# Two chained transformer blocks on one core: the streamed operands begin at another place in SBUF

## The chip, the cores and the metric

One core of a Trainium2 chip runs the whole program as one launch. The metric is the device time of one execution in microseconds (us); lower is better. Instruction durations are in nanoseconds (ns) where so marked.

## The reference, cut to what matters

Input is one sequence of 256 tokens with width 1024, in float32. Two blocks follow one another:

```python
h = h + 0.5 * swiglu_ffn(rmsnorm(h), ffn1_w_in, ffn1_w_out)      # 1024 -> 2 x 2816 -> 1024
u = rmsnorm(h) @ w_mix_in                                        # 1024 -> 3592
y = concat(short_conv_mixer(u), gated_deltanet_mixer(u))
h = h + y @ w_mix_out
h = h + 0.5 * swiglu_ffn(rmsnorm(h), ffn2_w_in, ffn2_w_out)
x = rmsnorm(h)
...
mod = silu(c) @ w_ada + b_ada                                    # scales and shifts of block 2
y = token_mixer(rms_norm(x) * (1 + scale1) + shift1)             # GLU + 31-tap conv, and MLA attention
x = x + gate1 * rms_norm(y)
h = rms_norm(x) * (1 + scale2) + shift2
x = x + gate2 * rms_norm(square(relu(h @ w_mlp_in)) @ w_mlp_out) # 1024 -> 4096 -> 1024
```

Nearly all arithmetic is products of 256 tokens with large weight matrices that come from HBM once.

## The kernel before, in words

**Slabs.** All weights come as slabs of 1 MB, 128 partitions by 2048 floats. Three buffers, each with three slots (`SLOTS`), hold them: `raw` (as loaded by SP's DMA queue), `wh` (ScalarE's rounding of `raw` to the fp32r format, `cast` L799 and `cast_in_loop` L805) and `wl` (VectorE's rest `raw - wh`, `sub` L1291 and `sub_in_loop` L1296). A slab's order is fixed by `slab_plan`; slab s takes slot s modulo 3.

**Split operands.** The activations are split in the same way: `xh` and `xl`, `yh` and `yl` hold 8 tiles of 128 x 256 floats each, `fh` and `fl` hold 2 such tiles of a feed-forward's inner half. Each product is three TensorE matmuls: high by high, high by low, low by high. The order is `(h, x), (h, y), (l, x)`.

**Who streams.** In `wide` (L2006) and `deep` (L2050) a 128 x 128 piece of `wh` or `wl` is the stationary operand, loaded by its own weight load, and a 256-column tile of x, y or f is the moving operand that streams through. A slab is 48 such pairs. `wide` is used with x in the first feed-forward, the first mixer, the GLU, the gates, the conv output and the MLP's first product; with y in the second feed-forward, the attention output and `w_out`. `deep` always streams `fh` and `fl`. In each feed-forward's loop a turn is: `wide` for a gate slab, `wide` for an up slab, `deep` for a down slab, then four one-column matmuls (`modulate`, L2098). L2154 is the last down slab, and L2416 and L2430 are three smaller slabs of the attention. In `row_products` (L2058) and at L2447 the roles are swapped: a piece of f, x or y is stationary and 512 columns of `wh` or `wl` stream.

**Where buffers lie.** `sb` allocates a buffer behind the one before it, in the order of the program. The sizes per partition give each buffer's start. In bytes modulo 512, with `con` beginning at 16512:

```
buffer     start mod 512    start minus wh's start, mod 512
wh, wl         192                0
xh, xl         192                0
fh, fl         128              448
yh, yl         256               64
```

Inside a buffer every 128 x 128 piece of weights begins a multiple of 512 bytes, and every moving tile a multiple of 1024 bytes, after the buffer's start. So a pair's distance modulo 512 is that of the two buffers in all its matmuls, whatever the slot.

`work1` holds the first block's buffers and is given back; `yh`, `yl` and `work2` are laid over it.

Of the kernel before, what the change touches and what calls it, by code (L numbers as in the profile page):

```python
# [8 lines left out]
F32 = mybir.dt.float32  # L9
F32R = mybir.dt.float32r  # L10
BF16 = mybir.dt.bfloat16
# [5 lines left out]
P = 128  # L17
# [51 lines left out]
N_CONST_FIRST = C["swap"]  # L69
N_CONST_BOTH = C["upper"]  # L70
LINE = 16


def whole_lines(n):

    return (n + LINE - 1) // LINE * LINE

# [200 lines left out]
def two_blocks(nc, a):  # L278
    with ExitStack() as ctx:
        def sem(name):  # L280
            return ctx.enter_context(nc.semaphore(name))

        def sb(name, shape, dt=F32, where=ctx):
            return where.enter_context(nc.sbuf_tensor(name, shape, dt))


        con = sb("con", [P, CON_FLOATS])
        raw = sb("raw", [P, SLOTS, SLAB])
        wh = sb("wh", [P, SLOTS, SLAB], F32R)
        wl = sb("wl", [P, SLOTS, SLAB], F32R)  # L290
        resid = sb("resid", [P, KT, T])
        xh = sb("xh", [P, KT, T], F32R)
        xl = sb("xl", [P, KT, T], F32R)
# [4 lines left out]
        mods = sb("mods", [P, 4, KT])  # L298
        c_act = sb("c_act", [P, LINE])[:, 0:KT]
        rstd = sb("rstd", [P, T])  # L300
        std = sb("std", [P, T])
        zero = sb("zero", [1, 512], BF16)
        fh = sb("fh", [P, 2, T], F32R)
        fl = sb("fl", [P, 2, T], F32R)
        hid = sb("hid", [P, 4, 2 * T])
        a_log = sb("a_log", [4, LINE])[:, 0:2]
        g_cum = sb("g_cum", [4, T])
        beta_row = sb("beta_row", [4, T])
        att_col = sb("att_col", [P, 16])

        with ExitStack() as first:
            work1 = sb("work1", [P, 17600], where=first)
        yh = sb("yh", [P, KT, T], F32R)
        yl = sb("yl", [P, KT, T], F32R)
        work2 = sb("work2", [P, 13552])
# [2327 lines left out]
```

## Time and profile before

| | |
|---|---|
| median of 3 runs | 1024.08 us (1023.53 to 1026.0) |
| the profiled execution's own time | 1023.69 us |
| its span in the trace | 1021.9 us |
| TensorE matmul busy | 1005.5 us (98%) |
| VectorE, ScalarE, GpSimd busy | 802.7 us (79%), 502.8 us (49%), 504.9 us (49%) |
| HBM traffic | 186.58 MB read, 184 GB/s over the span |
| granted TensorE clock | 0.9995 of full speed |

The span runs from the first to the last instruction in the trace; 1.8 us of the execution's own time lie outside of it. Busy time of TensorE is the union of matmuls that overlap: a matmul's record lasts some 280 ns, and the next begins some 115 ns after it. So the pace of a stretch is read from the starts of its matmuls and not from their durations.

### The profile page before, as it was taken

How to read it: one execution, taken by the hardware profiler on the slowest of the kernel's cores; microseconds unless marked ns; L12 is line 12 of the kernel's file. 1: busy time of each engine (PE TensorE's matmuls, PEld its weight loads, DVE VectorE, ACT ScalarE, POOL GpSimd, SP SyncE). 2: the span in 40 equal slices, each digit the busy share in tenths (PEclk: the TensorE clock that was granted, in tenths of full speed). 3: DMA queues.
4: the chain of work that ended last, by engine and by line, in shares of the span. 5: the costliest groups of instructions: out<-in, count | busy, mean ns of one | idle time of the engine just before them, and what ended most of it. 6: DMA issues, size and time to landing. Idle time of an engine off the chain costs nothing.

```text
span 1021.9 us, 19068 instructions
## 1 busy us (share of the span) xinstructions
PE 1005.5 (98%) x7777; PEld 962.6 (94%) x7777; DVE 802.7 (79%) x801; ACT 502.8 (49%) x590; POOL 504.9 (49%) x294
## 2 busy tenths in 40 slices
PE   9999999999999999999999999999989999999997
PEld 7999999998999999999999999998989979999996
DVE  5788767799985579878877859998988787768764
ACT  6343433477532464434343756667567454343432
POOL 4576757510033017657677789998940104314400
PEclk9999999999999999999999999999999999999999
DMA  8968677656240267576777365582236527675641
GB/s 265 333 208 273 217 256 237 207 143 188 87 162 1 83 207 237 189 266 218 243 250 246 90 214 166 122 245 83 84 101 222 172 62 236 229 235 185 218 152 42
DMA packets 165997, 188.33 MB, mean 184 GB/s; under 512 B 10574, under 2 KB 155548, under 8 KB 165820
## 3 DMA queue, kind: packets, MB, share of 16 engines
q1 hardware_dynamic: 165580, 186.13, 56.7%
q0 software_dynamic: 192, 1.36, 0.5%
q8 instruction: 35, 0.57, 0.2%
q10 hardware_dynamic: 176, 0.15, 0.1%
q14 instruction: 14, 0.11, 0.0%
HBM read 186.58 MB, written 1.05 MB: 184 GB/s over the span
## 4 chain that ended last, share of the span: by engine, by line
PE 88%; POOL 4%; DVE 4%; ACT 2%; issue 1%; DMA 0%; ACTq 0%; DVEq 0%; POOLq 0%
PE ps L2006 55%; PE ps L2050 11%; PE ps L2058 9%; PE ps L2283 2%; POOL work L768 2%; PE ps L2229 2%; POOL con L765 2%; PE ps L2416 1%; PE ps L2154 1%; PE ps L2098 1%; ACT wh L799 1%; DVE wl L1291 1%; POOL work L761 1%; PE ps L2017 1%; PE ps L2430 1%
## 5 line engine op out<-in xcount | busy, mean ns | idle before, releaser
L2006 PE MATMUL ps<-xh,wh 128*128 128x256 f32 x1208 | 345.6, 286 | 2.6 <-DVE xl L1640 0.9
L2006 PE MATMUL ps<-xl,wh 128*128 128x256 f32 x1208 | 341.8, 283 | 0.0
L2006 PE MATMUL ps<-xh,wl 128*128 128x256 f32 x1208 | 341.7, 283 | 0.0
L1296 DVE TENSOR_TENSOR wl<-raw,wh 128x2048 fp32r<-128x2048 f32 x78 | 244.1, 3129 | 54.0 <-ACT wh L805 54.0
L2006 PEld LDWEIGHTS ps<-xh,wh 128*128 128x128 f32 x1208 | 231.1, 191 | 7.0 <-issue 5.0
L2006 PEld LDWEIGHTS ps<-xl,wh 128*128 128x128 f32 x1208 | 231.3, 191 | 0.5
L2006 PEld LDWEIGHTS ps<-xh,wl 128*128 128x128 f32 x1208 | 231.2, 191 | 0.0
L805 ACT ACTIVATE wh<-raw 128x2048 fp32r<-128x2048 f32 x78 | 149.0, 1911 | 141.4 <-PE ps L2006 141.4
L1291 DVE TENSOR_TENSOR wl<-raw,wh 128x2048 fp32r<-128x2048 f32 (+1 forms) x72 | 177.0, 2465 | 33.9 <-ACT wh L799 33.2
L659 POOL TENSOR_TENSOR ada_raw<-ada_raw,c_act 128x2048 f32<-128x2048 f32 x24 | 90.3, 3764 | 209.8 <-DMA ada_raw<-in_w_ada 204.7
L799 ACT ACTIVATE wh<-raw 128x2048 fp32r<-128x2048 f32 (+1 forms) x74 | 138.9, 1882 | 65.6 <-PE ps L2006 51.8
L2006 PE MATMUL ps<-yh,wh 128*128 128x256 f32 x480 | 136.1, 284 | 1.7 <-DVE work L1811 1.7
L2006 PE MATMUL ps<-yh,wl 128*128 128x256 f32 x480 | 134.0, 279 | 0.0
L2006 PE MATMUL ps<-yl,wh 128*128 128x256 f32 x480 | 134.0, 279 | 0.0
L2006 PEld LDWEIGHTS ps<-yh,wh 128*128 128x128 f32 x480 | 90.1, 188 | 2.6 <-DVE work L1811 2.1
L662 POOL TENSOR_TENSOR ada_raw<-ada_raw 128x1024 f32<-128x1024 f32 x24 | 89.8, 3742 | 1.9
L2006 PEld LDWEIGHTS ps<-yh,wl 128*128 128x128 f32 x480 | 90.2, 188 | 0.0
L2006 PEld LDWEIGHTS ps<-yl,wh 128*128 128x128 f32 x480 | 89.9, 187 | 0.1
L2050 PE MATMUL ps<-fh,wh 128*128 128x256 f32 x320 | 89.2, 279 | 0.0
L2050 PE MATMUL ps<-fl,wh 128*128 128x256 f32 x320 | 89.2, 279 | 0.0
L2050 PE MATMUL ps<-fh,wl 128*128 128x256 f32 x320 | 89.2, 279 | 0.0
L692 POOL TENSOR_TENSOR work<-work 128x256 f32<-128x256 f32 x13 | 12.7, 977 | 128.2 <-ACT work L822 69.6
(415 smaller groups left out, 1859.2 us busy)
## 6 DMA issues: line engine op xcount, KB each, us to landing
raw<-in_ffn_w_in SPq DMA_DIRECT2D x43, 1024.0 KB, 7.3
ada_raw<-in_w_ada SPq DMA_DIRECT2D x24, 1024.0 KB, 5.0
raw<-in_ffn_w_out SPq DMA_DIRECT2D x22, 1024.0 KB, 4.9
raw<-in_w_in SPq DMA_DIRECT2D x18, 1024.0 KB, 5.4
raw<-in_w_mlp_in SPq DMA_DIRECT2D x16, 1024.0 KB, 5.6
raw<-in_w_mlp_out SPq DMA_DIRECT2D x16, 1024.0 KB, 4.9
raw<-in_w_mix_in SPq DMA_DIRECT2D x14, 1024.0 KB, 5.3
raw<-in_w_mix_out SPq DMA_DIRECT2D x4, 1024.0 KB, 5.2
```

The costliest lines, as they stand in the source:

```text
L659: pool.tensor_tensor(ada_raw[:, :, :], ada_raw[:, :, :], c_act[:, :].unsqueeze(2).to_broadcast([P, KT, 256]), ALU.mult).then_inc(S("ada_pa ...
L662: pool.tensor_tensor(flat[:, 0:1024], flat[:, 0:1024], flat[:, 1024:2048], ALU.add).then_inc(S("ada_part"), 1)
L765: ins = pool.tensor_scalar(tap_own[:, n, :], upad[:, t, k:k + T], tap(k, t), 0.0, ALU.mult, ALU.add)
L768: ins = pool.tensor_tensor(sums, sums, tap_own, ALU.add)
L799: act.activation(wh[:, s % SLOTS, 0:n], raw[:, s % SLOTS, 0:n], ACT.Copy).then_inc(high_done, 1)
L805: act.activation(wh[:, s % SLOTS, :], raw[:, s % SLOTS, :], ACT.Copy).then_inc(high_done, 1)
L1291: dve.tensor_tensor(wl[:, s % SLOTS, 0:n], raw[:, s % SLOTS, 0:n], wh[:, s % SLOTS, 0:n].bitcast(F32), ALU.subtract).then_inc(low_done, 1)
L1296: dve.tensor_tensor(wl[:, s % SLOTS, :], raw[:, s % SLOTS, :], wh[:, s % SLOTS, :].bitcast(F32), ALU.subtract).then_inc(low_done, 1)
L2006: mm = pe.matmul(bank[:, m * T:(m + 1) * T], w[:, k, m * P:(m + 1) * P], r[:, k, :], start=(m == 0 and k == 0 and j == 0), stop=(k == KT - ...
L2050: mm = pe.matmul(ps[m // 2][:, (m % 2) * T:(m % 2 + 1) * T], w[:, k, m * P:(m + 1) * P], r[:, k, :], start=False, stop=False, skip_group_c ...
L2058: mm = pe.matmul(ps[n][:, :], r[:, k, tk * P:(tk + 1) * P], w[:, k, half * 512:(half + 1) * 512], start=False, stop=stop, skip_group_check ...
L2229: mm = pe.matmul(unit(bank, u % 4), lhs(u), rhs(u), start=(u % 4 == 0), stop=True, skip_group_check=True)
```

## The change

Eight buffers get a fixed home modulo 512 bytes: `wh` and `wl` begin at 0, and `xh`, `xl`, `fh`, `fl`, `yh` and `yl` at 448. Ahead of a buffer that would begin elsewhere `sb` allocates a filler that nothing reads or writes. `next_byte` follows the allocation, and is set back where `work1` is given back. No instruction is added, removed or reordered. Fillers are 320 bytes ahead of `wh`, 448 ahead of `xh`, 64 ahead of `fh` and 384 ahead of `yh`; all that lies behind them moves along.

```diff
@@ -69,6 +69,9 @@
 N_CONST_FIRST = C["swap"]
 N_CONST_BOTH = C["upper"]
 LINE = 16
+TURN = 512
+HOMES = {"wh": 0, "wl": 0, "xh": 448, "xl": 448, "fh": 448, "fl": 448, "yh": 448, "yl": 448}
+FIRST_BYTE = 16512
 
 
 def whole_lines(n):
@@ -280,7 +283,15 @@
         def sem(name):
             return ctx.enter_context(nc.semaphore(name))
 
+        next_byte = [FIRST_BYTE]
+
         def sb(name, shape, dt=F32, where=ctx):
+            if name in HOMES:
+                fill = (HOMES[name] - next_byte[0]) % TURN
+                if fill:
+                    next_byte[0] += fill
+                    where.enter_context(nc.sbuf_tensor("before_" + name, [P, fill // 4], F32))
+            next_byte[0] += math.prod(shape[1:]) * (2 if dt == BF16 else 4)
             return where.enter_context(nc.sbuf_tensor(name, shape, dt))
 
 
@@ -308,8 +319,10 @@
         beta_row = sb("beta_row", [4, T])
         att_col = sb("att_col", [P, 16])
 
+        work_byte = next_byte[0]
         with ExitStack() as first:
             work1 = sb("work1", [P, 17600], where=first)
+        next_byte[0] = work_byte
         yh = sb("yh", [P, KT, T], F32R)
         yl = sb("yl", [P, KT, T], F32R)
         work2 = sb("work2", [P, 13552])
```

After it the distance from the weights, modulo 512, is 448 for all of x, y and f.

## Rows read from the trace of the kernel before

**Rows 1.** The page: span, and busy time of each engine.

```profile
span 1021.9 us, 19068 instructions
PE 1005.5 (98%) x7777; PEld 962.6 (94%) x7777; DVE 802.7 (79%) x801; ACT 502.8 (49%) x590; POOL 504.9 (49%) x294
```

**Rows 2.** The page: the chain that ended last, shares by engine and line.

```profile
PE 88%; POOL 4%; DVE 4%; ACT 2%; issue 1%; DMA 0%; ACTq 0%; DVEq 0%; POOLq 0%
PE ps L2006 55%; PE ps L2050 11%; PE ps L2058 9%; PE ps L2283 2%; POOL work L768 2%; PE ps L2229 2%; POOL con L765 2%; PE ps L2416 1%; PE ps L2154 1%; PE ps L2098 1%; ACT wh L799 1%; DVE wl L1291 1%; POOL work L761 1%; PE ps L2017 1%; PE ps L2430 1%
```

**Rows 3.** The chain in order of time: start, length (us), what, matmuls.

```profile
62.58 11.61 PE ps L2006 x96
74.19 5.46 PE ps L2050 x48
...
418.40 5.65 PE ps L2050 x48
...
576.56 69.44 PE ps L2006 x576
```

**Rows 4.** The page's groups: line, tiles, count, busy us, mean ns.

```profile
L2006 PE MATMUL ps<-xh,wh 128*128 128x256 f32 x1208 | 345.6, 286 | 2.6 <-DVE xl L1640 0.9
...
L2006 PE MATMUL ps<-yh,wh 128*128 128x256 f32 x480 | 136.1, 284 | 1.7 <-DVE work L1811 1.7
...
L2050 PE MATMUL ps<-fh,wh 128*128 128x256 f32 x320 | 89.2, 279 | 0.0
```

**Rows 5.** Timeline of TensorE, 256 moving columns: start, length (us), line, tiles.

```profile
60.03 0.28 PE L2050 MATMUL ps<-fh,wh 128*128 128x256 f32 x1
...
61.73 0.28 PE L2050 MATMUL ps<-fh,wh 128*128 128x256 f32 x1
...
64.31 0.28 PE L2006 MATMUL ps<-xh,wh 128*128 128x256 f32 x1
...
68.99 0.28 PE L2006 MATMUL ps<-xh,wh 128*128 128x256 f32 x1
...
401.89 0.28 PE L2050 MATMUL ps<-fh,wh 128*128 128x256 f32 x1
...
406.13 0.28 PE L2050 MATMUL ps<-fh,wh 128*128 128x256 f32 x1
...
408.00 0.28 PE L2006 MATMUL ps<-yh,wh 128*128 128x256 f32 x1
...
415.42 0.28 PE L2006 MATMUL ps<-yh,wh 128*128 128x256 f32 x1
```

**Rows 6.** Timeline of TensorE where the first feed-forward's `deep` begins.

```profile
108.73 0.28 PE L2006 MATMUL ps<-xh,wl 128*128 128x256 f32 x1
...
109.33 0.28 PE L2050 MATMUL ps<-fl,wh 128*128 128x256 f32 x1
```

**Rows 7.** Timeline of TensorE, roles swapped, 512 moving columns.

```profile
681.36 0.40 PE L2447 MATMUL ps<-wl,yh 128*128 128x512 f32 x1
...
685.56 0.40 PE L2447 MATMUL ps<-wl,yh 128*128 128x512 f32 x1
...
855.09 0.39 PE L2058 MATMUL ps<-wl,fh 128*128 128x512 f32 x1
...
859.89 0.39 PE L2058 MATMUL ps<-wl,fh 128*128 128x512 f32 x1
...
1010.86 0.40 PE L2058 MATMUL ps<-wl,xh 128*128 128x512 f32 x1
...
1015.63 0.39 PE L2058 MATMUL ps<-wl,xh 128*128 128x512 f32 x1
```

**Rows 8.** Stretches: length, busy of PE, PEld, DVE, ACT, POOL; clock, DMA, GB/s.

```profile
62.19:79.60 17.41, 17.41 (x151) 17.41 (x150) 14.99 (x7) 6.91 (x5) 12.25 (x4) 1.00 0.71 234
214.50:244.00 29.50, 29.50 (x244) 29.24 (x244) 27.70 (x40) 19.54 (x25) 0.00 (x0) 1.00 0.62 180
646.00:660.00 14.00, 14.00 (x109) 13.69 (x109) 13.86 (x15) 8.45 (x14) 13.22 (x13) 1.00 0.57 131
```

## The prediction

> **What bounds the kernel now.** I read the page first: TensorE is busy for 98% of the span, VectorE for 79% [rows 1]. The chain of what ended last says the same in another way: 88% of the span is TensorE's own work, 55% of it at L2006 and 11% at L2050; GpSimd and VectorE hold 4% each [rows 2]. So the time is a count of matmuls times their pace. Then I read the chain in order of time, which gives the pace of whole slabs, and there the surprise is: in the first feed-forward 96 matmuls of `wide` take 11.61 us and 48 of `deep` take 5.46 us, that is 120.9 and 113.8 ns each, with equal shapes [rows 3, 4]. In the second feed-forward the same `deep` takes 5.65 us, 117.7 ns each [rows 3]. Last I took the timeline and divided the time between two starts, well inside a stretch, by the matmuls between them [rows 5]:
>
> - x streams past the weights (distance 0): 39 starts in 4.68 us, 120.0 ns
> - y streams (distance 64): 63 starts in 7.42 us, 117.8 ns
> - f streams in the first feed-forward (distance 448): 15 starts in 1.70 us, 113.3 ns
> - f streams in the second feed-forward (distance 448 too): 36 starts in 4.24 us, 117.8 ns
>
> [...] The last line of the list is the one to keep in mind: one and the same distance runs at two paces.
>
> [...]
>
> [...]
>
> **The change part by part.** *Fillers.* They issue nothing: no instruction, DMA or wait is added or moved, on any queue. Cost 0.
>
> *x from distance 0 to 448.* L2006 has 3 x 1208 = 3624 such matmuls [rows 4]. Not all set the end: L2006 with x at 120.0 and y at 117.8 ns comes to 3624 x 0.1200 + 1440 x 0.1178 = 604.5 us, and the chain holds 55% of 1021.9 = 562 us of it [rows 1, 2, 4], so 0.93 of what a matmul gives is kept. Where the pace goes is not known; the two values seen at distance 448 bound it. At 113.3 ns: 6.7 ns x 3624 x 0.93 = 22.6 us less. At 117.8 ns: 2.2 ns x 3624 x 0.93 = 7.4 us less.
>
> *y from 64 to 448.* 3 x 480 = 1440 matmuls [rows 4]. At 113.3 ns 4.5 ns x 1440 x 0.93 = 6.0 us less; at 117.8 ns nothing.
>
> *f stays at 448.* Its 960 matmuls (3 x 320) are half at 113.3 and half at 117.8 ns now, all in the chain: at those paces 480 of each come to 111 us, and 11% of the span is 112 us [rows 2]. What runs ahead of them changes. All fast: 4.5 ns x 480 = 2.2 us less. All slow: 2.2 us more.
>
> *Swapped roles.* At L2058 the distance stays. At L2447 y goes from 64 to 448, where f has 228.6 instead of 233.3 ns: 24 x 4.7 ns = 0.1 us, left out. The smaller uses of x and y at other lines (L2154, L2416, L2430) would add under 1 us and are left out too.
>
> *Other engines.* VectorE, ScalarE and GpSimd read the moved buffers with the same instructions; I take 0. What can eat a gain is VectorE where it is nearly full. In the first feed-forward it is busy for 14.99 of 17.41 us per turn; at 113.3 ns the turn's 96 x-matmuls give back 0.64 us and 16.77 are left, which still covers it. In the first mixer it has 27.70 of 29.50 us, and 240 matmuls would give back 1.6, leaving 27.9; from 646 to 660 us it has 13.86 of 14.00 and the gain there (up to 0.64 us) is lost [rows 8]. Over such places I take 1.5 us off the largest gain and 0.7 us off half of it. What is late next there is `wl`, which TensorE waits for before a slab.
>
> **Which pace?** Four facts. Inside a slab the weights' address runs through 8 KB and the pace doesn't change, so more than the distance modulo 512 would have to act through something else than higher address bits. Where `deep` follows x it begins at x's 120.0 ns (five starts in 0.60 us) and only then drops to 113.3 [rows 5, 6]. Where it follows y, at 117.8 ns, it stays at 117.8 for the slab [rows 5]. So at distance 448 both paces hold themselves, and what ran before selects one. After the change no stream runs at distance 0, and each stage comes into its pace from a pause or from the one-column matmuls, which these rows don't show for 448. The stages (two feed-forward loops, the first mixer, the GLU and gates, the MLP) are few and long. I have no reason to give them all the same pace, so I forecast half and half: x gains (6.7 + 2.2) / 2 = 4.45 ns, 4.45 x 3624 x 0.93 = 15.0 us; y gains 2.25 ns, 3.0 us; f as now, 0; VectorE takes 0.7 back. Sum 17.3 us. Against the profiled execution's own 1023.69 us (1.8 us more than its span) that is 1006.4 us; the median of the runs shown lies 0.4 us higher, within what runs differ by. I say **1006 us**.
>
> **The rivals.**
>
> - *All fast.* The distance alone decides, and the slow second `deep` was only y's legacy. 22.6 + 6.0 + 2.2 - 1.5 = 29.3 us less: 994 us. For it: the slow pace at 448 has been seen only behind y. Against it: it held for 48 matmuls with nothing to restore it.
> - *All slow.* 448 comes out at 117.8 unless x at distance 0 ran just before, which never happens now. 7.4 us less on x, nothing on y, 2.2 us more on the first feed-forward's f: 1018.5 us. For it: 117.8 is the pace of two of the three streams already.
> - *Slower: the streamed operand's own start decides.* The weights' start never varied before, so the list above can as well be read as: a start of 192 bytes modulo 512 costs most, 256 less, 128 least. The new start, 448, lies as far from a multiple of 128 as 192 does (64 bytes past one). If it costs what 192 costs, y's 1440 matmuls go up by 2.2 ns (x 0.93, 2.9 us), the first `deep`'s 480 by 6.7 ns (3.2 us) and the second's by 2.2 ns (1.1 us): 1031 us. It decides if the pace at 448 is above some 118.7 ns: there the 1.3 ns won on 3624 x 0.93 matmuls (4.3 us) are what y (1.2 us) and f (2.6 and 0.4 us) lose. Against it: with swapped roles the moving start is fixed and the pace still goes from 227.1 to 233.3 ns.
> - *Nothing.* The paces belong to the code around each stream and not to addresses: 1024 us. Against it: `wide` is one code at 120.0 with x and 117.8 with y.
>
> **How the numbers follow.** Half and half 0.36, all fast 0.27, all slow 0.19, slower 0.13, nothing 0.05. The range leaves out the last two (0.18) and reaches from below all fast (994, less 3 for the small terms and VectorE's part) to above all slow (1018.5, plus 2.5 if one mixer stage keeps x's pace): 991 to 1021 us. A change under 0.3%, 3 us, can't be told from none here. All fast, half and half and most of all slow (0.15) are faster by more: 0.78. The rest of all slow and nothing make 0.09, slower 0.13.
>
> **What would show it.** In the changed kernel's timeline each stretch of 256-column matmuls has a pace to be read as above. Right: no stretch left at 120.0 ns, some at 113.3 and some at 117.8, by stage, and VectorE over 90% busy in the mixer. All fast: 48-matmul pieces of 5.44 us throughout the chain. All slow: the first feed-forward's `deep` at 5.65 us instead of 5.46. The forecast falls if x stays at 120.0 ns or a pace above it turns up, or if another engine ends more of the chain than now.

## Result, and the profile after

The changed kernel takes 1016.81 us (median of 4 runs, 1014.69 to 1017.9) against 1024.51 us before, measured beside it: ratio 0.9921, 95% interval 0.9901 to 0.9942. That is faster by 7.7 us, or 0.8%. The forecast's sum was 17.3 us, so the sign was right and the size less than half.

Line numbers are 13 higher than before: `wide` is L2019, `deep` L2063, `row_products` L2071, the one-column matmuls L2111. The page of the changed kernel, with span, busy time of each engine, and the chain's shares by engine and by line:

```profile
span 1015.0 us, 19068 instructions
...
PE 994.7 (98%) x7777; PEld 950.4 (94%) x7777; DVE 795.4 (78%) x801; ACT 502.6 (50%) x590; POOL 505.8 (50%) x294
...
PE 79%; DVE 11%; POOL 4%; ACT 3%; issue 2%; DMA 0%; ACTq 0%; DVEq 0%; POOLq 0%
PE ps L2019 47%; PE ps L2063 11%; PE ps L2071 9%; DVE wl L1304 3%; PE ps L2296 2%; POOL work L781 2%; DVE ps L1696 2%; POOL con L778 2%; PE ps L2242 2%; PE ps L2167 1%; ACT wh L812 1%; PE ps L2111 1%; POOL work L774 1%; PE ps L2429 1%; PE ps L2460 1%
```

Against [rows 1] the busy shares have hardly moved: TensorE's 98% stays, VectorE's 79% becomes 78%. The chain says what they hide: TensorE's part of it went from 88% [rows 2] to 79%, VectorE's from 4% to 11%.

The chain of the changed kernel in order of time (start, length in us, what, matmuls) gives the paces:

```profile
27.20 10.89 PE ps L2019 x96
38.09 5.44 PE ps L2063 x48
...
61.28 11.41 PE ps L2019 x96
72.70 5.65 PE ps L2063 x48
...
386.51 11.10 PE ps L2019 x96
397.61 5.44 PE ps L2063 x48
...
403.39 11.42 PE ps L2019 x96
414.81 5.65 PE ps L2063 x48
...
846.25 5.47 PE ps L2019 x48
```

Ninety-six matmuls in 10.89 us and 48 in 5.44 are 113.4 ns each; 11.41 and 5.65 us are 118.9 and 117.7 ns with the entry counted, and well inside the slab 117.8. So each feed-forward has the fast pace in its first turn and the slow one in all later turns. The first loop's `deep` went from 5.46 [rows 3] to 5.65 us, as much as x gained there (11.61 to 11.41): the turn takes 17.41 us before and after. The MLP (last line) is fast throughout: 5.47 us for 48, which took 5.76 before. Nowhere does x run at 120.0 ns any more.

**What was won and what arrived.** I paired the 6876 matmuls on weights of the two traces in program order. "Won" is the sum of the differences in local pace (mean over three starts); "lead" is how much earlier the same matmul starts in the changed kernel. Times are before's. This table is the ledger of the text below; it holds for the two profiled executions, whose spans differ by 6.9 us.

| stretch, us | won by pace | lead, from | to | gained |
|---|---|---|---|---|
| 0 to 45, first slabs | 1.1 | 0.3 | 1.3 | 1.0 |
| 45 to 203, first feed-forward's loop | 0.0 (x +1.8, f -1.8) | 1.3 | 1.4 | 0.1 |
| 203 to 400, first mixer | 4.1 | 1.4 | 3.4 | 2.0 |
| 400 to 566, second feed-forward | 0.3 | 3.4 | 3.6 | 0.3 |
| 566 to 656, GLU | 1.7 | 3.6 | 5.3 | 1.7 |
| 656 to 770, attention | 2.8 | 5.3 | 1.2 | -4.2 |
| 770 to 832, conv output, `w_out` | 1.6 | 1.2 | 2.5 | 1.3 |
| 832 to the end, MLP | 4.5 | 2.5 | 6.8 | 4.4 |

TensorE's paces won 16.1 us and 6.5 arrived. Nearly all of the rest is lost at two places, 2.1 us in the mixer and 7.0 in the attention. The chain of the changed kernel where the attention begins shows on what:

```profile
654.65 1.79 DVE work L1734
...
656.46 1.01 DVE wl L1304
...
658.31 2.14 DVE yl L1724 x2
660.45 1.44 DVE work L1743
...
662.69 1.88 DVE wl L1304
...
664.61 6.00 PE ps L2429 x36
670.61 5.44 PE ps L2443 x48
...
754.65 7.24 PE ps L2019 x48
```

Ten microseconds of VectorE stand there: it normalizes the latents (L1724 to L1746) and splits the slab that L2429 needs. Before, the same stretch of the chain was TensorE alone, `wide` into L2416 (the first two lines; the others are the 5.92 us named below and the MLP's 5.76 of above):

```profile
648.59 11.50 PE ps L2006 x96
660.09 12.89 PE ps L2416 x108
...
756.97 5.92 PE ps L2006 x48
...
849.03 5.76 PE ps L2006 x48
```

TensorE's waits say the same (engine, line, waited for, us in total, times, longest), the first at the end of the 31-tap convolution, the second for that slab:

```profile
PE ps L2540 <- DVE work L1813: 2.7, 1, 2.7
PE ps L2429 <- DVE wl L1304: 1.8, 1, 1.8
```

Before, TensorE didn't wait for that slab at all, and at the convolution's end it waited 1.6 us:

```profile
PE ps L2527 <- DVE work L1800: 1.6, 1, 1.6
```

And at each of the two waits the granted clock falls. Windows of the changed kernel (columns as in [rows 8], the clock is the third from the right):

```profile
665.50:668.80 3.30, 3.30 (x19) 3.30 (x18) 3.27 (x4) 2.81 (x5) 3.22 (x2) 0.54 0.89 274
751.20:757.40 6.20, 4.82 (x17) 3.93 (x18) 6.17 (x10) 1.11 (x2) 0.40 (x1) 0.50 0.33 112
```

The granted clock is 0.50 for 3.4 us in all at the first (665.8 to 669.2, from 1.2 us behind the wait's end) and for 6.8 us at the second (751.1 to 757.9, from 0.7 us before its end). Before, it stood at 1.00 from 10.5 to 1020.8 us, up to the last microsecond of the span. The chain has the price: 36 matmuls at L2429 take 6.00 us, 4.1 at 113.3 ns each, and the 48 at 754.65 take 7.24 us, 5.92 before. So of the 7.0 us lost in the attention the two waits are 2.9 (4.5 against 1.6) and the low clock behind them is some 3.2. There were three things to settle: does the distance set the pace, what chooses between the two paces at 448, and who took the lead back.

### The profile page after: what moved, and what is told of

Same layout as the page of the kernel before. It is cut to its first block, busy times and chain, and to the rows that moved or that the text cites. A ratio compares the mean times of both kernels' runs of the same rounds, so it can differ in the third digit from the quotient of the medians.

```text
span 1015.0 us, 19068 instructions
## 1 busy us (share of the span) xinstructions
PE 994.7 (98%) x7777; PEld 950.4 (94%) x7777; DVE 795.4 (78%) x801; ACT 502.6 (50%) x590; POOL 505.8 (50%) x294
## 4 chain that ended last, share of the span: by engine, by line
PE 79%; DVE 11%; POOL 4%; ACT 3%; issue 2%; DMA 0%; ACTq 0%; DVEq 0%; POOLq 0%
PE ps L2019 47%; PE ps L2063 11%; PE ps L2071 9%; DVE wl L1304 3%; PE ps L2296 2%; POOL work L781 2%; DVE ps L1696 2%; POOL con L778 2%; PE ps L2242 2%; PE ps L2167 1%; ACT wh L812 1%; PE ps L2111 1%; POOL work L774 1%; PE ps L2429 1%; PE ps L2460 1%
## 5 line engine op out<-in xcount | busy, mean ns | idle before, releaser
L2019 PE MATMUL ps<-xh,wh 128*128 128x256 f32 x1208 | 341.1, 282 | 3.5 <-DVE xl L1653 1.0
L2019 PE MATMUL ps<-xl,wh 128*128 128x256 f32 x1208 | 336.8, 279 | 0.0
L2019 PE MATMUL ps<-xh,wl 128*128 128x256 f32 x1208 | 336.8, 279 | 0.0
L2019 PEld LDWEIGHTS ps<-xh,wh 128*128 128x128 f32 x1208 | 227.7, 189 | 7.8 <-issue 5.1
L2019 PEld LDWEIGHTS ps<-xl,wh 128*128 128x128 f32 x1208 | 228.0, 189 | 0.5
L2019 PEld LDWEIGHTS ps<-xh,wl 128*128 128x128 f32 x1208 | 227.4, 188 | 0.0
L2019 PE MATMUL ps<-yh,wh 128*128 128x256 f32 x480 | 136.9, 285 | 1.2 <-DVE work L1824 0.7
L2019 PE MATMUL ps<-yl,wh 128*128 128x256 f32 x480 | 134.9, 281 | 0.0
L2019 PE MATMUL ps<-yh,wl 128*128 128x256 f32 x480 | 134.8, 281 | 0.0
L675 POOL TENSOR_TENSOR ada_raw<-ada_raw 128x1024 f32<-128x1024 f32 x24 | 97.6, 4069 | 1.9
L2019 PEld LDWEIGHTS ps<-yh,wh 128*128 128x128 f32 x480 | 90.9, 189 | 2.7 <-DVE work L1824 1.4
L2019 PEld LDWEIGHTS ps<-yl,wh 128*128 128x128 f32 x480 | 91.7, 191 | 0.1
L2019 PEld LDWEIGHTS ps<-yh,wl 128*128 128x128 f32 x480 | 91.4, 190 | 0.0
L2063 PE MATMUL ps<-fh,wh 128*128 128x256 f32 x320 | 89.8, 280 | 0.0
L2063 PE MATMUL ps<-fl,wh 128*128 128x256 f32 x320 | 89.8, 280 | 0.0
L2063 PE MATMUL ps<-fh,wl 128*128 128x256 f32 x320 | 89.8, 280 | 0.0
```

The costliest lines, as they stand in the source:

```text
L675: pool.tensor_tensor(flat[:, 0:1024], flat[:, 0:1024], flat[:, 1024:2048], ALU.add).then_inc(S("ada_part"), 1)
L2019: mm = pe.matmul(bank[:, m * T:(m + 1) * T], w[:, k, m * P:(m + 1) * P], r[:, k, :], start=(m == 0 and k == 0 and j == 0), stop=(k == KT - ...
L2063: mm = pe.matmul(ps[m // 2][:, (m % 2) * T:(m % 2 + 1) * T], w[:, k, m * P:(m + 1) * P], r[:, k, :], start=False, stop=False, skip_group_c ...
```

## The experiments

### Is it the distance? e1 and five other layouts

```diff
 # e1: the changed kernel with before's distances; weights at 0
-HOMES = {"wh": 0, "wl": 0, "xh": 448, "xl": 448, "fh": 448, "fl": 448, "yh": 448, "yl": 448}
+HOMES = {"wh": 0, "wl": 0, "xh": 0, "xl": 0, "fh": 448, "fl": 448, "yh": 64, "yl": 64}
```

> All buffers from wh on lie 320 bytes further than before the change, with the distances of before (x 0, f 448, y 64 modulo 512), so every start modulo 512 is new. Theory A, the distance sets the pace: the paces of before come back, x at 120.0 ns, y at 117.8, f at 113.3 behind x and 117.8 behind y, and the time is 1023 to 1026 us. Rival B, the streamed operand's own start sets it: x now starts at 0, f at 448 and y at 64, none of which was seen before the change, so at least one of the three paces moves by over 2 ns; if 448 itself is what makes f fast or slow, f has the paces of the changed kernel.

1023.81 us, every pace as before. Its chain, at the place of the changed kernel's third and fourth line above:

```profile
62.44 11.61 PE ps L2019 x96
74.06 5.46 PE ps L2063 x48
```

x lies here at another start than before (0 instead of 192), f at 448 instead of 128 and y at 64 instead of 256. The paces didn't follow the starts, so the distance decides, and the rival of the operand's own start falls. The layouts below say so once more: in e4 x begins at 448 and in e3 y does, as in the changed kernel, and both run at 120.0 ns.

The other layouts put the weights at 192 and the operands at other distances, always through `HOMES`:

```diff
 # distances from the weights: x, f, y
+# e3: 128, 192, 256
+# e4: 256, 320, 384
+# e5: 224, 192, 192
+# e6: 224, 224, 192
+# e9: 160,  96,  32
```

> The weights begin where they did before the change; x lies 128, f 192 and y 256 bytes past them modulo 512. Theory A: each stream has a pace of its own distance, from 113 to 120 ns, and 113.3 and 117.8 ns are not the only ones or are reached at other distances too; a distance whose stretches all show 113.3 ns from any way in would be better than 448. Rival D, only distance 0 is dear and all others share the two paces of 448: x, f and y all show 113.3 or 117.8 ns by the way in, and the time is 1012 to 1019 us.

> As the scan before it, with x 256, f 320 and y 384 bytes past the weights. Theory A: three more paces; 256 shows with x what it showed with y. Rival D: 113.3 or 117.8 ns by the way in, 1012 to 1019 us.

> The weights begin as before the change; x lies 224, f 192 and y 176 bytes past them modulo 512. So far 0 and 256 gave 120.0 ns, 64 and 320 117.8 (64 once 113.3), 128 and 384 118.6 or 120.0, 192 and 448 113.3 or 117.8. Theory A2, the distance modulo 256 sets the paces and a collision between the two reads is what costs: near 192 the pace changes gradually or in steps of 2.2 ns, and one of 176 and 224 may lack the slow pace. If x at 224 shows 113.3 ns in all its stretches the time is 1000 to 1006 us; if it shows 117 to 120 ns, 1016 to 1025 us. Rival D2, what counts is how the starts lie in lines of 64 bytes: 176 and 224 are odd multiples of 16 and 32 and both are slower than any seen, over 120 ns.

> As the one before, with x 208, f 192 and y 160 bytes past the weights. Theory A2: 208 has one or both of the paces of 192, 160 lies between those of 128 and 192 (113.3 to 120.0 ns). Rival D2: both over 120 ns.

> The last three distances in steps of 32 bytes, with the weights where they were before the change: x 160, f 96 and y 32 bytes past them (starts come out rounded up to 32 bytes; the scan meant for x 208 and y 176 had in truth x 224, f 192 and y 192, and the one after it x and f 224 and y 192). So far, modulo 256: 0 gives 120.0 ns, 64 117.8, 128 118.6 or 120.0, 192 113.3 or 117.8, 224 118.3 alone. Theory A2, a collision between two reads that repeats every 256 bytes: 160 lies next to 192 and has 113.3 ns in some or all of its stretches; 32 and 96 lie between dear neighbours and have 116 to 120 ns. Rival H: 113.3 ns belongs to 192 alone; 160 has one pace over 117 ns like 224.

In the built programs of e5 and e6 `wh` begins at 54464, `xh` at 112032 and `yh` at 158080 in both, and `fh` at 143232 and 143264, which gives the distances of the list and not all that their expectations name. One run each: 1023.6, 1028.88, 1023.04, 1024.56 and 1025.54 us. Paces in ns per matmul of 256 columns, well inside the stretches, all at a granted clock of 1.00. The last column has one stretch for each: from start to start in us, with the number of matmuls between (36 where none is named).

| distance modulo 256 | paces seen | where | read from |
|---|---|---|---|
| 0 | 120.0 | x before and e1, y in e3, x in e4 | e1 x 28.39 to 32.71; e3 y 382.35 to 386.67; e4 x 20.67 to 24.99 |
| 32 | 116.7, 117.8 | y in e9 | e9 y 407.98 to 412.18; 394.71 to 398.95 |
| 64 | 117.8 (113.3 in a stretch or two of e1, e11 and e14) | y before and e1, f in e4 | e1 y 383.43 to 387.67 (766.07 to 770.15); e4 f 38.20 to 42.44 |
| 96 | 120.0 | f in e9 | e9 f 39.35 to 43.67 |
| 128 | 118.6, 120.0 | x in e3, y in e4 | e3 x 28.15 to 36.69 (72); 45.89 to 50.21; e4 y 390.62 to 397.74 (60); 383.94 to 388.26 |
| 160 | 117.3, 118.7, 120.0 | x in e9 | e9 x 27.95 to 36.40 (72); 185.30 to 193.85 (72); 220.54 to 224.86 |
| 192 | 113.3, 117.8 | f before, all in the changed kernel, f in e3, f and y in e5, y in e6 | changed kernel x 22.00 to 26.08; 44.64 to 48.88; e3 f 57.27 to 61.35 |
| 224 | 118.3 | x in e5, x and f in e6 | e5 x 22.04 to 26.30; e6 f 39.52 to 43.78 |

The starts of e3, two for each pace of x (distance 128), then f (192) and y (256):

```profile
28.15 0.28 PE L2019 MATMUL ps<-xh,wl 128*128 128x256 f32 x1
...
36.69 0.28 PE L2019 MATMUL ps<-xh,wl 128*128 128x256 f32 x1
...
45.89 0.28 PE L2019 MATMUL ps<-xl,wh 128*128 128x256 f32 x1
...
50.21 0.28 PE L2019 MATMUL ps<-xl,wh 128*128 128x256 f32 x1
...
57.27 0.28 PE L2063 MATMUL ps<-fh,wh 128*128 128x256 f32 x1
...
61.35 0.28 PE L2063 MATMUL ps<-fh,wh 128*128 128x256 f32 x1
...
382.35 0.28 PE L2019 MATMUL ps<-yl,wh 128*128 128x256 f32 x1
...
386.67 0.28 PE L2019 MATMUL ps<-yl,wh 128*128 128x256 f32 x1
```

0 and 256 give the same pace (120.0), 64 and 320 share 117.8, and 192 and 448 have the same two: in the pairs that ran, the pattern repeats every 256 bytes, not 512. The swapped roles (512 columns, L2071 and L2460) show it more plainly, as the two distances of a pair there lie within 1 ns of each other. First to last start of a stretch, 22 or 23 matmuls apart:

| distances | ns | read from |
|---|---|---|
| 0, 256 | 227.4, 227.8 | before x, 23 in 5.23 us from 1010.40; e4 x, 23 in 5.24 from 1015.64 |
| 64, 320 | 233.6, 233.5 | before y, 22 in 5.14 from 680.42; e4 f, 23 in 5.37 from 847.20 |
| 128, 384 | 232.2, 232.7 | e3 x, 23 in 5.34 from 1010.29; e4 y, 22 in 5.12 from 682.77 |
| 192, 448 | 229.6, 228.7 | e3 f, 23 in 5.28 from 843.33; changed kernel f, 23 in 5.26 from 840.59 |

But the order is another one: distance 0 is the dearest where x streams and the cheapest where x is stationary. With 256 columns only 192 has 113.3 ns as a matter of course, and it has 117.8 too. So rival D, that only distance 0 is dear, falls with 120.0 ns at 96 and 128, and neither D2's paces over 120 at 224 nor A2's 113.3 at 160 came. The chains of e5 and e9, one slab pair each (x at 224 and 160, f at 192 and 96), with 48 at 117.9 and at 119.8 ns in the second lines:

```profile
62.27 11.47 PE ps L2019 x96
73.74 5.66 PE ps L2063 x48
```

```profile
62.35 11.37 PE ps L2019 x96
73.72 5.75 PE ps L2063 x48
```

So the same 48 matmuls of f take 5.44 us in the changed kernel (at 38.09) and 5.75 in e9, both at a granted clock of 1.00.

### What chooses the pace? e2, e8, e12

In the changed kernel both loops turn slow at their first one-column matmuls. Its timeline of TensorE there:

```profile
43.15 0.28 PE L2063 MATMUL ps<-fl,wh 128*128 128x256 f32 x1
43.26 0.28 PE L2063 MATMUL ps<-fh,wl 128*128 128x256 f32 x1
43.37 0.50 PE L2111 MATMUL ps<-con,ada_sum 128*128 128x1 f32 x4
43.73 0.36 PE L2019 MATMUL ps<-xh,wh 128*128 128x256 f32 x1
...
44.17 0.28 PE L2019 MATMUL ps<-xh,wh 128*128 128x256 f32 x1
...
44.88 0.28 PE L2019 MATMUL ps<-xh,wh 128*128 128x256 f32 x1
```

The last two lines are six matmuls apart: 0.71 us, 118 ns. In front of the four it was 113. So one more product was put behind them; its result is never used.

```diff
 # e2, behind modulate(...) in both feed-forward loops; e8: 16 columns instead of 512
+                    pe.matmul(ps[6][:, :], zero[0:1, 0:P], zero[0:1, :], start=True, stop=True, skip_group_check=True)
```

> The changed kernel with one more matmul per turn of both feed-forward loops, behind the one-column matmuls: a one-row bf16 product of zeros, 512 columns wide, into a PSUM bank that is free there. The same product ran just before three stretches that settled at 113.3 ns. Theory A, at distance 448 both paces hold themselves and the way in selects: both loops run at 113.3 ns, a turn loses 144 x 4.45 = 0.64 us and gains at most 0.22 us for the product; 20 turns give 8.4 us or more, 1006 to 1009 us. Rival C, the loops are slow for another reason (the other engines' work in them, the loop's instruction fetch): the pace stays at 117.8 ns and the time rises by up to 4.3 us, to 1017 to 1021 us.

> The changed kernel with a zero product of 16 columns, where the run with 512 columns had its one, behind the one-column matmuls of both feed-forward loops. With 512 columns a turn won 0.64 us by the pace and paid 0.41 for the product. Theory A: the product's kind selects the pace and not its length: 113.3 ns again, and a turn pays some 0.2 us: 20 x 0.44 = 8.8 us less than the changed kernel if nothing takes it back, and 1008 to 1012 us as part of it was taken back by the stages behind. Rival G, the pace is selected by the exact time between the last short matmul and the next stream, so that another length may select the other pace: 117.8 ns, and the time is 1018 to 1022 us.

e2 takes 1013.06 us, ratio 0.991 (0.9888 to 0.9932); e8 1013.7 us, 0.9904 (0.9882 to 0.9925). e2's chain, then e8's:

```profile
43.11 11.10 PE ps L2019 x96
54.21 5.44 PE ps L2063 x48
```

```profile
145.92 11.57 PE ps L2019 x96
157.49 5.65 PE ps L2063 x48
163.59 11.09 PE ps L2019 x96
174.69 5.44 PE ps L2063 x48
```

With the product the same addresses run at 113.3 ns in nearly every turn: e2 and e8 have one slow turn of 20 each, both in the first loop (the first two of e8's lines are its one), where the changed kernel has 18. So what lies at the entry of a stretch can choose the pace, and the stretch keeps it. By the ledger of above e2's paces win 5.0 us in the first loop, of which 1.2 arrive: the product itself costs nearly 0.4 us per turn (7.7 us busy for the 20). So the paces came as theory A had them and the times didn't: 1006 to 1009 and 1008 to 1012 us were forecast.

The instructions at the entry are not all of it. In e5 the second loop's y and f lie at 192, which is 448 modulo 256, and eight of its ten turns run at 113.3 ns with no product added; in e6 nine of ten do for y. In the changed kernel the same loop at the same distance modulo 256 has one of ten. Two starts of e5's second loop, 36 matmuls and 4.08 us apart:

```profile
406.89 0.28 PE L2019 MATMUL ps<-yh,wh 128*128 128x256 f32 x1
...
410.97 0.28 PE L2019 MATMUL ps<-yh,wh 128*128 128x256 f32 x1
```

So the paces that occur repeat every 256 bytes, and which of the two a stretch gets depends on something more.

```diff
 # e12: e8's product in the loops, and the same in front of one slab of the mixer and of the GLU
+                mix(n, reset=(n == 1))
+                wide(s + 1, ps[5 + 2 * (n % 2)], xh, xl, reset=(n == 0))
```

> The changed kernel with the zero product of 16 columns behind the one-column matmuls of the two feed-forward loops, and two more: ahead of the first mixer's second slab and ahead of the GLU's second slab. Theory A: most stretches of all stages at 113.3 ns; the GLU's 528 matmuls behind it at 113.3 give 2.3 us and the mixer's 240 1.1 us on top of the run with the loops alone. What VectorE and GpSimd end behind the GLU takes back most of it: 1009 to 1013 us. Rival: the product selects the pace in the loops only, by its place there: the two stages stay at 117.8 ns, 1012 to 1015 us.

1014.34 us, ratio 0.9909 (0.9893 to 0.9926). The GLU's long stretch came out at 113.3 ns for most of its length, the mixer's 240 matmuls stayed at 117.8, and 16 of the 20 loop turns were fast. The product is no switch that always works, and more fast stretches brought nothing more. The GLU's stretch was also seen at 113.3 ns in e2, e7, e10 and e11, and at 117.8 for most of it in the changed kernel and e8, with the same instructions up to there in e7, e10 and the changed kernel: its entry falls one way or the other from run to run.

### Is y worth anything? e11

```diff
-HOMES = {... "yh": 448, "yl": 448}
+HOMES = {... "yh": 64, "yl": 64}
```

> One part alone: x goes to 448 as in the change, y stays at 64 and f at 448. Theory A: both feed-forward loops run as in the changed kernel (x, f and y at 117.8 ns), the MLP at 113.3, and the time is 1016 to 1019 us: the y part of the change is worth under 1.5 us. Rival: y at 448 brought part of the gain, and without it the time is over 1019 us.

1015.15 us in one run, with y at 117.8 ns in all stretches but one and the MLP and the GLU fast. Moving y shows no gain here: in the changed kernel its 2.4 us of won pace lie mostly in the mixer and the attention, where lead is lost anyway. But one run doesn't settle it, as this one's GLU alone won 2.4 us more than the changed kernel's.

### Does the clock take the lead back? e7 and e10

Theory E: the low clock at the two waits makes half of what is lost there, so that a kernel whose clock stays up would take 1013 to 1015 us. Rival F: VectorE and GpSimd end these stretches, whatever the clock.

```diff
 # in front of the two waits: e7 products of one row of zeros, e10 of 128 rows of ones and constants
+                    for _ in range(14):   # e7
+                        pe.matmul(ps[3][:, 0:T], zero[0:1, 0:P], zero[0:1, 0:T], ...)
+                    for _ in range(8):    # e10
+                        pe.matmul(ps[3][:, 0:T], ones, con[:, 0:T], ...)
...
+                    for _ in range(12):   # e7: zero, 512 columns; e10: as here
+                        pe.matmul(ps[1][:, 0:T], ones, con[:, 0:T], ...)
```

> The changed kernel with zero products (one row, bf16) in two of TensorE's waits: 14 of 256 columns ahead of the wait for the second query slab, 12 of 512 columns ahead of the wait for the end of the convolution. [...] Rival F, the loss is only that VectorE and GpSimd end these stretches and TensorE comes there early: the clock stays up and the time is 1016 to 1018 us, as without the products.

> As the run with zero products in two waits, but the fillers are full products: 128 rows by 256 columns of constants, 8 ahead of the second query slab's wait and 12 ahead of the wait for the end of the convolution. [...] Rival F: the clock stays up and the time stays at 1016 to 1018 us, since the stages there are ended by GpSimd's and VectorE's convolution.

e7: 1015.78 us, ratio 0.993 (0.9911 to 0.995). e10: 1016.09 us, 0.9933 (0.9916 to 0.9949). A window of e7 behind the convolution, and two of e10 over both places:

```profile
749.50:755.80 6.30, 4.72 (x22) 4.73 (x23) 6.27 (x9) 2.46 (x4) 2.20 (x2) 0.50 0.54 166
```

```profile
655.00:690.00 35.00, 35.00 (x237) 31.18 (x236) 31.27 (x32) 23.30 (x34) 33.68 (x24) 1.00 0.60 181
690.00:754.00 64.00, 63.55 (x451) 56.75 (x451) 55.21 (x111) 43.62 (x89) 48.98 (x54) 1.00 0.26 83
```

e10 keeps a granted clock of 1.00 at both places and is no faster than the changed kernel. Its lead over before still falls from 8.9 us at 656 to 3.0 at 770. Its eight products of the first place show as 16 matmuls and stand in its chain for 3.45 us, and the twelve of the second run for 5.34 us and leave no wait behind them, so much of the fall is their own price. e7 arrives with 9.4 us and has 3.9 left at 770. It has no low clock at the first place, but neither have e2 and e11, which have no products there; at the second TensorE stands still for another 1.67 us behind the products, and the clock falls to 0.50. So holding the clock up gave no time that can be measured (1016.09 us in e10, where theory E had 1013 to 1015), and neither run says what the low clock costs by itself.

### Does the convolution take it back? e13, e14, e15

These three leave out part of the 31-tap convolution, so their products are not the reference's. Theory H: the convolution takes back what TensorE wins. With a shorter one TensorE would wait neither in front of L2540 nor for the slab of L2429, and the new distances would gain 11 to 12 us (e13 against e14). Rival I: the lead shrinks there for another reason.

```diff
 # e13 (new distances) and e14 (old distances)
+                    if g and k in (2, 3, 5, 6, 9, 10):          # GpSimd, second pair of tiles
+                        continue
-            taps_left = [(group, k) for group in DVE_TILES for k in range(TAPS)]
+            taps_left = [(group, k) for group in DVE_TILES for k in range(TAPS) if k not in range(2, 12)]
-                    convolve((2, 6, 6)[n - 1])
+                    convolve((1, 3, 3)[n - 1])
-                convolve(3)                                      # in the loop over the latents' slabs
+                convolve(1)
 # e15: e13 and e8's product in the feed-forwards' loops
```

> The changed kernel with less of the 31-tap convolution: GpSimd leaves out 6 of its second pair's taps and VectorE 10 of 31 taps of its two pairs, so this convolution is not the reference's. [...] Rival I (the lead shrinks there for another reason, such as other paces of TensorE): the gain stays at 7 to 8 us with no wait left.

> The same cut of the convolution at the old distances (x 0, y 64, f 448). Theory H: VectorE and GpSimd held the kernel before at only one place there (1.6 us of wait in front of the convolution's sums), so the cut gives 1.5 to 3 us, about 1021 us. Rival I: as much as in the run before.

> The cut of the convolution at the new distances, and the 16-column zero product in the feed-forwards' loops. Theory H: these loops' lead also arrives at the end: 3 us less than the run with the cut alone or a little more, and no wait in front of L2540. Rival I: as the uncut pair, 2 us less or nothing.

Against 1023.9 us of the kernel before: e13 1012.76 us, ratio 0.9888 (0.9873 to 0.9903); e14 1023.5 us, 0.9999 (0.999 to 1.0008); e15 1013.0 us, 0.9895 (0.988 to 0.991). With the cut, the new distances are worth 0.9999 - 0.9888 = 1.1%, 11.4 us by the ratios and 10.7 by the medians, where the uncut pair has 7.7. That is theory H's size. Where it arises shows in the lead of e13 over the changed kernel, as the two differ by the cut alone (times here are the changed kernel's). In the GLU e13 gains 1.8 us, since its stretch came in mostly fast this time; that is no merit of the cut. Where the attention begins all of this is lost again: the lead falls from 1.7 us at 651 to 0.0 at 688. The chain of e13:

```profile
658.31 2.14 DVE yl L1726 x2
660.45 1.44 DVE work L1745
...
662.68 1.88 DVE wl L1306
...
664.61 6.00 PE ps L2431 x36
```

TensorE could have come 1.7 us earlier, and L2431 goes on at 664.61, as L2429 does in the changed kernel, behind the same chain of VectorE. That the wait for the slab goes, as H had it, was wrong: the work there is the latents' normalization and the slab, which the cut leaves alone. At the convolution's end, from 722 to 769 us, e13 gains 4.1 us on the changed kernel, and 4.0 are left at the end, as much as the medians differ by (1016.81 and 1012.76). Its waits at the two places, and the 48 matmuls behind the second, which took 7.24 us:

```profile
PE ps L2431 <- DVE wl L1306: 1.8, 1, 1.8
...
PE ps L2542 <- DVE work L1815: 0.8, 1, 0.8
```

```profile
751.89 5.92 PE ps L2021 x48
```

So of the 4.1 us that the convolution's end cost the changed kernel, 2.8 passed before these 48 matmuls began, and 1.3 came with the granted clock of 0.50 under the first 3.2 us of them; in e13 it is 1.00 there.

At the old distances the cut saves 0.4 us by the medians, where theory H had 1.5 to 3. e14's trace doesn't say why: it gains 2.6 us on before's around the convolution's end, but was 2.1 behind it there, 1.2 of them lost in the attention, and whether the cut did that isn't shown. e15 doesn't settle what the loops' lead is worth: it reaches 656 us with 9.8 us of lead over e14, 1.9 more than e13, leaves the attention with 5.3, 0.7 more, and ends no faster. But six of its 20 turns were slow, its GLU came in mostly slow, and its conv output was slow too, for 1.1 us behind the attention.

## Why the prediction was wrong in size

Each term of its sum beside what the ledger shows for it:

| term | forecast, us | measured, us |
|---|---|---|
| x, pace alone | 16.1 (15.0 / 0.93) | 15.2 |
| y, pace alone | 3.2 (3.0 / 0.93) | 2.4 |
| f | 0 | -1.5 |
| lost on the way (0.93 kept, 0.7 to VectorE) | -2.0 | -9.6 |
| sum | 17.3 | 6.5 |

The measured sum is that of the two profiled executions; the medians differ by 7.7 us.

- **That the distance matters** held: e1 gives every pace back. Repeating every 256 bytes, it is finer than the 512 that I argued with. In the two roles the order differs: with x, y and f moving distance 0 is the dearest of the three then seen (120.0 ns, against 117.8 at 64 and 113.3 or 117.8 at 448), and with swapped roles the cheapest (227.1 ns, against 233.3 and 228.6 [rows 7]).
- **Two paces at 448, chosen by what ran before**, held. "Half and half" came near as well: of the matmuls with a clear pace 43% of x and 33% of y are fast. It was a coin for each stage without a reason, and on f it was wrong: 10% fast, so the first loop's `deep` lost what x won. That part of the all-slow rival came true, and the two loops, nearly a third of the time, gained 0.3 us together. All of it is 3.2 us of the miss.
- **What is kept of it** failed, and it is the step that made most of the miss: the term "0.93 kept, 0.7 to VectorE" stood at 2.0 us and measured 9.6, 7.6 us of the miss. I took the chain's share of `wide` before, 0.93, as the part of each gain that arrives, and at the place where VectorE has 13.86 of 14.00 us busy [rows 8] I let only the gain made there be lost, "up to 0.64 us". But that place, without slack, took lead that was won upstream of it. TensorE came there 5.3 us early and 2.8 were left at 690 us; the convolution's end, which the sum didn't name, took more, and 1.2 remained at 770. e13 shows both: 1.7 us more of lead vanish to 0.0 at the first place, and a shorter convolution gives 4.1 us back at the second. The row was the right one; it was priced for its own stretch and not for what reaches it. In the mixer another 2.1 us were lost, though not where VectorE's 27.70 us were taken to fit: from 213 to 246 us the 0.5 us that the pace won all arrived, and the losses lie behind it, 0.9 us of them from 287 to 298 and 0.7 from 379 to 400.
- **Swapped roles** held for y: from its first to its last start it went from 5.14 us at L2447 (680.42) to 5.04 at L2460 (677.84), 0.1 us. That the distance stays at L2058 was wrong for x's 24 matmuls, which went from 5.23 us (1010.40) to 5.26 (1003.53); that is 0.03 us.
- **The rivals.** "All slow" forecast 1018.5 us and stands nearest to the time, for another reason: 16.1 us were won, where it had 5.2 won and kept. "All fast" would not have reached 994: in e2 some 28 us are won by pace, and 1013 us come out, after some 8 us for the 20 products themselves and the same losses in the attention. "Own start" fell with e1, "nothing" with the verdict.
- **What would show it.** No 120.0 left and a mix of 113.3 and 117.8 by stage, as named; and the sign named for a failing forecast, another engine with more of the chain, is there with VectorE's 11%. VectorE over 90% busy in the mixer told nothing: it was 94% busy there before (27.70 of 29.50 us [rows 8]).

e2, e8 and e12 stand slightly below the changed kernel (0.9904 to 0.991 against 0.9921), with intervals that overlap.

Open: what in the chip makes the distance matter (no run shows the collision of two reads that A2 supposed), what at an entry selects the pace, and whether a shorter chain of VectorE where the attention begins would let the lead through, as no run shortened it. The low clock behind that wait, some 1.9 us, has no test of its own either, since the fillers of e7 and e10 cost time.

## What to carry to other kernels

Here the faster bound engine delivered only up to the next place where another engine had no slack, and that place took lead won upstream, not just the gain made inside it (5.3 us at 656, 2.8 at 690): run the lead along the program, stage by stage, and subtract at each such place. Where equal matmuls run at unequal paces, compare starts inside stretches and vary the distance between the stationary and the moving operand; test it by moving both, as e1 did. And where two paces hold themselves, as 113.3 and 117.8 ns did at 448, look at the few instructions in front of the stretch before counting on either.

## What the runs showed of the hardware

- The pace of fp32r matmuls with 256 columns and a weight load each went from 113.3 (changed kernel) to 120.0 ns (before) with the distance of the two operands' starts, modulo 256 bytes, at a granted clock of 1.00; with 512 columns and the roles swapped it went from 227.4 ns (before, distance 0) to 233.9 (e9, distance 96: 23 in 5.38 us from 844.51).
- At distance 192 or 448 two paces, 113.3 and 117.8 ns, held themselves for up to hundreds of matmuls (117.8 for 538 in the changed kernel from 577.41 us, 113.3 for 439 in e2 from 574.16), and a discarded product of 16 columns at the entry turned 117.8 into 113.3 in most turns (two fast turns of 20 without it, 19 with it in e8, 16 in e12, 14 in e15).
- The granted clock stood at 0.50 for 6.8 us in e7 (749.4 to 756.3), from the start of a wait of 1.67 us that came behind twelve products of one row (2.76 us) and four more matmuls. In e10 it stayed at 1.00 at the same place, with 24 matmuls of 128 rows (5.34 us) and no wait behind them. Rows and lengths differ together here, so the runs don't say which of them mattered.
- The low clock behind the convolution's end cost 1.3 us: the same 48 matmuls took 7.24 us in the changed kernel, with 0.50 granted over the first 3.2 us of them, and 5.92 at 1.00 in e13.
